# Long VectorE steps of the front allowed between a group's last dots and its weights

**Trace summary.** The page is one execution under the profiler, slowest core; times in us unless marked ns, Lnnn a source line. Parts: engine busy times, 40 slices in busy tenths (PEclk is TensorE's granted clock), DMA queues, the critical chain, the costliest instruction groups (busy, mean ns, idle before and its releaser), DMA issues.

```text
span 3164.9 us, 28192 instructions
## 1 busy us (share of the span) xinstructions
PE 2361.8 (75%) x7332; PEld 1248.4 (39%) x7332; DVE 2507.5 (79%) x5552; ACT 998.0 (32%) x2275; POOL 1337.3 (42%) x1152
## 2 busy tenths in 40 slices
PE   8689886699889796776888788777687755555555
PEld 7556454255444453223554334344233211111111
DVE  1577879679889799887777888779977788887887
ACT  2133511521556311334116756312122221112112
POOL 0133332333333332444333434433344477767774
PEclk9889898799899898988998999888889977777777
DMA  6899798899888998999999999999999999999998
GB/s 246 308 348 394 295 405 359 315 378 408 339 338 330 367 396 336 353 387 389 419 419 389 377 364 412 379 420 402 368 401 416 422 422 422 422 422 422 421 422 347
DMA packets 181717, 1200.68 MB, mean 379 GB/s; under 512 B 20304, under 2 KB 20304, under 8 KB 50128
## 3 DMA queue, kind: packets, MB, share of 16 engines
q0 software_dynamic: 147456, 1073.81, 84.0%
q1 hardware_dynamic: 34128, 125.34, 10.2%
HBM read 1190.67 MB, written 8.39 MB: 379 GB/s over the span
## 4 chain that ended last, share of the span: by engine, by line
DVE 30%; DMA 28%; PE 23%; ACT 11%; issue 6%; POOL 2%; POOLq 0%; DVEq 0%; ACTq 0%; SPq 0%
DMA ring<-in_uv,idx 15%; DVE ring L1199 13%; DMA ring<-in_uv,cur_idx 11%; PE vacc L1024 9%; DVE acc L1219 7%; PE bank L1062 5%; ACT L817 4%; PE bank L1130 3%; ACT g_ge L838 1%; ACT diag L842 1%; POOL ring L800 1%; PE bank L1058 1%; DVE lt L1336 1%; DVE g_w L1208 1%; DMA x_scratch<-xb 1%
## 5 line engine op out<-in xcount | busy, mean ns | idle before, releaser
L1024 PE MATMUL vacc<-ring,diag 128*128 128x512 f32 x1872 | 1171.0, 753 | 737.8 <-ACT diag L842 737.6
L800 POOL DMA_INDIRECT ring<-in_uv,idx x800 | 927.2, 1159 | 1646.5 <-PE vacc L1024 854.7
L1199 DVE CUSTOM_DVE_ANT_0 ring<-ring,xn 128x1024 f32<-128x1024 f32 x1024 | 1228.7, 1221 | 234.7 <-DMA ring<-in_uv,idx 190.9
L1024 PEld LDWEIGHTS vacc<-ring,diag 128*128 128x128 f32 x1872 | 392.0, 227 | 1383.1 <-ACT diag L842 1033.6
L1219 DVE SCALAR_TENSOR_TENSOR acc<-ring,g_w,acc 128x512 f32<-128x512 f32 (+1 forms) x854 | 688.9, 807 | 40.2
L838 ACT ACTIVATE g_ge<-dots 128x2 f32<-128x2 f32 (+1 forms) x448 | 91.2, 204 | 1682.0 <-DVE dots L1199 1681.4
L842 ACT ACTIVATE diag<-ident,g_w 128x128 f32<-128x128 f32 x936 | 322.0, 393 | 122.5 <-DVE g_w L1208 122.4
L800 POOL DMA_INDIRECT ring<-in_uv,cur_idx x224 | 286.4, 1279 | 145.0 <-POOL cur_idx L789 80.1
L1062 PE MATMUL bank<-hT,wpool 128*128 128x256 f32 (+2 forms) x1280 | 289.2, 384 | 1.4 <-ACT hT L872 1.4
L1062 PEld LDWEIGHTS bank<-hT,wpool 128*128 128x128 f32 x1280 | 222.8, 195 | 77.3 <-issue 20.4
L817 ACT ACT_TABLE_LOAD x189 | 242.5, 1283 | 4.2 <-PEq L1497 0.8
(11 more groups left out here) (143 smaller groups left out, 1685.5 us busy)
## 6 DMA issues: line engine op xcount, KB each, us to landing
wpool<-in_w_in SPq DMA_DIRECT2D x96, 512.0 KB, 7.9
wpool<-in_peer_wq SPq DMA_DIRECT2D x64, 512.0 KB, 9.5
wpool<-in_w_out SPq DMA_DIRECT2D x32, 512.0 KB, 7.9
ring<-in_uv,idx POOLq DMA_INDIRECT x800, 10.2
xb<-in_x SPq DMA_DIRECT2D x15, 512.0 KB, 8.2
x_scratch<-xb SPq DMA_DIRECT2D x8, 512.0 KB, 9.5
acc<-x_scratch SPq DMA_DIRECT2D x8, 512.0 KB, 8.6
out<-acc SPq DMA_DIRECT2D x8, 512.0 KB, 7.8
```

Source lines behind the costliest of these rows:

```text
L800: nc.gpsimd.indirect_dma_start(ring[:, s, :], None, uv, bass.IndirectOffsetOnAxis(ap=row, axis=0))\
L1024: ins = nc.tensor.matmul(vacc[:, :], diag[:, q * group_of(c) + s, :], ring[:, q * group_of(c) + s, D:D + PE_COLS], start=first and s == 0, ...
L1199: ins = nc.vector.tensor_tensor_reduce(out=ring[:, s, 0:D], in0=ring[:, s, 0:D], in1=xn[:, c % 2, :], scale=1.0, scalar=0.0, op0=ALU.mult, ...
```

**Starting point.**

- median time, three runs: 3169.45 us
- profiled execution: 3166.99 us, span 3164.9 us
- PE busy: 2361.8 us (75%)
- DVE busy: 2507.5 us (79%), 5552 instructions
- ACT busy: 998.0 us (32%)
- POOL busy: 1337.3 us (42%)
- moved by DMA: 1200.68 MB, mean 379 GB/s
- chain that ended last: DVE 30%, DMA 28%, PE 23%, ACT 11%, issue 6%

**Computes.**

```python
def reference(x, ...):
    h = rmsnorm(x, mix_norm_g)
    q, k, v, gb, gc, hc = split(h @ w_in, 6)              # "proj"
    o_attn = stick_breaking_attention(q, k, v)            # "att_..."
    o_conv = short_gated_conv(gb, gc, hc, conv_w, conv_b) # "gate_h", "conv_..."
    x = x + concat(rmsnorm(o_attn), rmsnorm(o_conv)) @ w_out
    xn = rmsnorm(x, ffn_norm_g)
    return rmsnorm(x + peer(xn), final_norm_g)

def peer(xc):                                             # for each chunk of 128 tokens
    q = (xc @ wq).reshape(128, 8, 256)                    # 8 heads
    v1, i1 = top_k(q[..., :128] @ keys[0], 16)            # "top_keys"
    v2, i2 = top_k(q[..., 128:] @ keys[1], 16)
    cand = v1[..., :, None] + v2[..., None, :]            # "pair_sums"
    best, pos = top_k(cand, 16)                           # "top_pairs"
    idx = take_along_axis(i1 * 128 + i2, pos)             # "look_up"
    g = softmax(best)
    act = gelu(einsum('td,thkd->thk', xc, u_tab[idx]))    # the dots
    return einsum('thk,thkd->td', g * act, v_tab[idx])    # the weighted sum
```

**Change tried.** When the front's steps are placed, the kernel before stopped after part 1 of a group as soon as the next step had more than 2.0 us of VectorE work by the program's cost table; that step, and all behind it, waited for the place after part 2. The changed kernel has no such stop. Cost table, goals and the steps themselves are unchanged; chunk 0's own steps and batch 0's front are not placed by this loop.

```diff
-LONG_STEP = 2.0
...
-    def dve_time(step):
-        return sum(COST.get(name, 0.0) for eng, name, *_ in step if eng == "dve")
-
...
                     goal = total[busy] * (done + 0.01) / ((b - a) * SLOTS * PARTS - ahead)
                     while nxt[busy] < len(steps[busy]) and spent[busy] < goal:
-                        if part == 1 and dve_time(steps[busy][nxt[busy]]) > LONG_STEP:
-                            break
                         spent[busy] += weight(busy, steps[busy][nxt[busy]])
                         out += phases(steps[busy][nxt[busy]])
                         nxt[busy] += 1
```

**Forecast.** Gathers and VectorE were taken to bound the kernel in turns while a later batch's front is woven into the chunks. 3169.45 us less 3 us gain plus 9 us cost gave about 3175 us, range 3152 to 3203 us.

**Effect.** About level: a run takes 0.38% less time than it did.

The changed kernel took 3156.95 us in the median (3152.76 to 3161.21), 12 us less than the kernel before in the same comparison (3169.2 us): ratio 0.9962, 95% interval 0.9950 to 0.9974. Its profiled execution took 3156.52 us, span 3154.5 us. The work is the same: VectorE is busy 2505.6 us against 2507.5 us, and the mean granted clock of TensorE is 0.87 in both. Read against the schedule of both programs, the change fills 37 places between a group's last dots and its weights: 14 in chunks 0 and 1, 11 in chunk 2, none in chunk 3, 12 in chunks 4 and 5. In each, a long step stands that stood behind part 2 before.

What follows compares the result with a forecast made beforehand.

Steps and rivals of the forecast that it cites:

- The number of places: Of some 90 searches, pair searches and look-ups in the chunks with a woven front, a third, 30 to 40, move.
- The gain, 3 us: Ahead of the weights, long steps hide VectorE's 0.27 us gelu waits: 9 us at most, a third counted, 3 us.
- The cost, 9 us: Ring slots release about 3.8 us later; one moved step in five opens a gather gap: 27 us, a third counted.
- GpSimd's wait behind VectorE's weights and adds: Sign for the cost of later slot release: GpSimd already waits 257.4 us behind this line's weights and adds.
- That gathers take part of it back: Where gathers lead, hiding the gelu wait only becomes a wait for rows, so a third of 9 us is counted.
- The way to the other side: In the search stretch, long steps also cover longer gelu waits, 40.7 us in 72, and slots stay covered: 3158 us.

**Why the prediction was wrong.**

The forecast was 3175 us, slower by 6 us; the kernel took 3156.95 us against 3169.2, ratio 0.9962 (0.9950 to 0.9974). The time lay inside the range of 3152 to 3203 us, and the change stayed within 0.5%, as was held likeliest. But it went the other way: a small gain and a larger cost had been added up, and both terms were wrong.

**The main cause.** In the stretch where the next batch's keys are searched (chunk 2, about 1030 to 1439 us) VectorE's own work leads. After each group's dots it stood idle until ScalarE's gelu came, mostly 0.27 us, and some 2.5 us where ScalarE had other work. In eleven groups of that chunk the change gives VectorE a long step to do in that time. With only the VectorE part of the steps moved, in these eleven places alone, the kernel took 3159.21 us against 3166.59, ratio 0.9976 (0.9967 to 0.9985), and the chunk 402.3 us instead of 409.7; with the whole change it took 402.0 us. With the TensorE and ScalarE parts moved and the VectorE part left, the chunk took 408.9 us. In all, three traces with no such place have 408.6 to 409.7 us for the chunk and four with eleven have 402.0 to 405.1 us. The remaining difference between 0.9976 and 0.9962 is within the two intervals, and no run isolates its source. Slots 512 to 544 at the start of chunk 4 took 86.8 and 87.1 us in the two traces with whole steps moved there, 90.6 us before, and 89.4 to 93.1 us in three more with that chunk left as before.

**The number of places: right, with a slip in the kind.** 30 to 40 were estimated, counting key searches, pair searches and look-ups; 37 were filled, 30 of them by these and seven by steps of attention, the output projection and the norm behind it.

**The gain, 3 us: a term that was mis-sized.** Some 9 us of idle time were counted, 0.27 us in each of 35 places, and two thirds were written off as turning into waits for gathered rows. In the trace the 37 places held 15.7 us of idle time, since three (two look-ups and one key search) had 2.58, 2.51 and 1.43 us instead of 0.27. The look-ups waited 1.07 and 0.97 us for other ScalarE work in their new places and so won about 1.5 us each. And a third was too little. The eleven places of chunk 2 held 7.5 us of idle time; the chunk became 7.7 us shorter, and the kernel with VectorE's part moved in these places alone was 7.4 us faster, so about all of it was kept. The profile before had the numbers for it: 40.7 us of waiting for the gelu against 12.0 us for rows in that stretch.

**The cost, 9 us: the step that failed.** That the weights of a moved group come later by about the length of the step was right: measured from the group ahead of it, in chunk 2 by 3.48 us for four of the key searches and by 2.5 to 4.1 us for the other steps. From this it was concluded that every fifth opens a gap in the gathers that is lost time, mostly where VectorE leads. In chunk 2 no such cost shows, as the chunk became shorter by the whole idle time of its places. The same step stood behind the adds before and held up the following group by as much; now the following group comes 0.36 us earlier, and of the four groups in the ring of eight slots one releases its two late. The wait for rows in that chunk rose by 2.5 us only. Where four of the eight slots hang on one group, in chunks 0 and 1, the delay does reach the gathers: the wait for rows there rose from 63.6 to 74.0 us. Yet with the stop dropped in these chunks alone the ratio was 1.0000 (0.9988 to 1.0013), so within some 4 us it cost nothing in the end. GpSimd's wait behind VectorE's weights and adds, taken as a sign of danger, was no measure of it: it went down from 257.4 to 221.4 us, while the wait behind TensorE's half of the sum went up from 1052.1 to 1117.1 us.

**That gathers take part of it back: right in kind, wrong in place.** When all 34 long steps of chunk 2 stood ahead of the weights, the gelu wait fell by 14.2 us, the wait for rows rose by 9.9 us, and the chunk was 401.4 us in the one trace, hardly shorter than with eleven; the ratio was 0.9961 (0.9947 to 0.9975). The forecast expected this in the stretches where gathers lead. In chunks 4 and 5, where DMA was 0.97 to 0.98 busy before, the wait for rows stayed the same (70.7 and 70.4 us) while the gelu wait fell from 51.0 to 45.2 us. Whether the twelve places there shortened the run is not shown: with 23 places from chunk 2 on the ratio was 0.9972 (0.9963 to 0.9981), with VectorE's part in the eleven of chunk 2 alone 0.9976 (0.9967 to 0.9985). The Trainium skill, in "Perfetto Trace Analysis", section "Optimization Strategy", says that a kernel may have regimes with a different most-contended engine in each, and that one looks for the gaps on the engine of that regime. The trace agrees for chunk 2, where VectorE waited 33.1 us for the gelu and 6.7 us for rows: between 1150 and 1250 us four gaps of 0.27 us were worth 0.36 us each.

**The way to the other side**, named as 3158 us with the longer waits covered and the slots still fed, came nearest to what happened. That the number fits is in part luck: no sum stood behind it, only three of the 37 places had a longer wait, and over the whole execution the wait for rows rose from 190.9 to 203.1 us.

**What to carry to other kernels.**

An engine that leads a stretch and waits at a fixed point for a short answer from another engine should be given independent work right there. Price the gain by the idle time ahead of each place, with the few long waits counted one by one. Don't charge the delay of the following work where the same piece stood just behind it before: only the order changes, and in chunk 2, with four groups of two in the ring, nothing was lost by it. Where a group holds half of the ring, look at the waits for rows. Move such a step whole unless nothing on the other engines hangs on it: in all 37 places both halves moved alone made the kernel slower, by 0.35 and 0.38%, while in chunk 2 VectorE's half alone gained 0.24%.

**What the runs showed of the hardware.**

A step that took the place of an idle gap was worth more than the gap. The profile shows 0.27 us of idle time, and the group-to-group time fell by 0.36 us, since the search's first instruction starts together with the 0.08 us read-out of the last dot (both at 1151.73 us), while the weights had waited for its end. The same 0.36 us stands behind all four key searches that the change moved between 1150 and 1250 us.

An in-order queue turned one engine's missing answer into another's wait. With TensorE's and ScalarE's half of an attention step left behind the weighted sum, ScalarE stood 5.48 us ahead of a small activation, and the gelu behind it, 0.20 us long, came so late that VectorE lost 6.88 us. The Trainium skill, in "TensorE: Matmul & The Clock Gate", section "Architectural detail: the array is 16× 32×32, not 1× 128×128", calls the queues of ScalarE and VectorE strict FIFO; by that rule the gelu could not pass, and the trace agrees.
